# Encoder layer: the gate's half of eight output-projection tiles moved beside attention units 4 to 7

## The edit

The first eight tiles of the projection (block 0, rows 0 to 7) are split in two. Their eight matmuls with `mixG` are computed in units 4 to 7 (from step 139 on, two tiles a unit, eight matmuls in ten steps, every 16 steps) in bank 7 between the groups of the spatial gating, and VectorE adds the result to `h`. Their eight matmuls with `mixA` stay in unit 9 and behind, where such a tile now takes 14 steps; the other tiles of block 0 take 17, those of block 1 16, and a tile's last three steps hold no matmul. Each weight tile of the eight is loaded as two halves, and the weight slots are renumbered to fit.

```diff
-        wsrc += [wo_d[t] for t in range(16)] * 2 + [wo_d[t] for t in OJ]
+        wsrc += [wo_d[t][:, 1024:2048] for t in range(8)] + [wo_d[t][:, 0:1024] for t in range(8)] + [wo_d[t] for t in range(8, 16)]
+        wsrc += [wo_d[t] for t in range(16)] + [wo_d[t] for t in OJ]
...
-        FILL = (0, 0, 0, 1, 1, 1, 2, 1, 1, 1, 2, 1, 1, 1, 2, 1)
-        proj = [(b, j, n) for b in range(2) for j in range(16) for n in range(16)]
+        halves = {}
+        for j in range(8):
+            for n, t_ in enumerate((0, 1, 2, 4, 5, 6, 8, 9)):
+                halves[4 * 32 + 11 + 16 * j + t_] = (j, n)
         fills = {}
...
+        s_ = 9 * 32 + 6
+        tiles = [(b, j) for b in range(2) for j in range(16)][:30]
+        for b, j in tiles:
+            s_ += 4 * ((b, j) == (1, 0))
+            ns = list(range(8 if b == 0 and j < 8 else 0, 16))
+            twice, skip = ((), (2, 5, 8, 11)) if len(ns) == 8 else ((3, 8) if b == 0 else (3, 7, 11), ())
+            for t_ in range(15):
+                take = 0 if t_ in skip else 2 if t_ in twice else 1
+                if ns:
+                    fills[s_] = [(b, j, n) for n in ns[:take]]
+                    ns = ns[take:]
+                    s_ += 1
+            assert not ns
+            s_ += 3
...
+            def project_half(j, n):                 # TensorE
+                kc = n + 8
+                if n == 0:
+                    weight(WOH + j)
+                    pe.wait_ge(*bank7[0][0].at(bank7[0][1]))
+                    pe.wait_ge(*d_m.at(("mix", 7)))
+                m = mm(ps[:, 7, 0:NB], wt(WOH + j)[:, kc, :], mixG[:, n, 0:NB], n == 0, n == 7)
+                if n == 7:
+                    m.then_inc(*pe_w.mark(("half", j)))
+                    used(WOH + j, pe_w, ("half", j))
+                    bank7[0] = (d_h, ("half", j))
...
                 if s < NSTEP:
                     scores(s)
+                if s in halves:
+                    project_half(*halves[s])
...
+            def project_half(j):                    # VectorE
+                hd = h[:, j, 0:NB]
+                ve.wait_ge(*pe_w.at(("half", j)))
+                if j % 2 == 0:
+                    ve.wait_ge(*h_in[j // 2].at("first"))
+                tt(hd, hd, ps[:, 7, 0:NB], ALU.add).then_inc(*d_h.mark(("half", j)))
...
             for s in range(NSTEP + LAG):
                 u, hs = s // 32, s % 32
+                if s in halves and halves[s][1] == 7:
+                    project_half(halves[s][0])
```

More of the change, by code:

```diff
@@ L224, in h2 @@
             return h[:, j, 0:1024].rearrange("p (a b) -> p a b", a=2)
-        WK, WV, WKR, WQ, WO, WFF = 0, 6, 14, 28, 40, 88
+        WK, WV, WKR, WQ, WOH, WO, WFF = 0, 6, 14, 28, 40, 48, 96
         wsrc = [wk_d[t] for t in range(2, 8)]
@@ L251, in build @@
         NWT = len(wsrc)
-        MID = (0, 6, 1, 2, 7, 3, 4, 8, 5, 0, 9, 6, 1, 10, 2, 7, 11, 3, 4, 12, 8, 5, 0, 9, 6)
+        MID = (2, 6, 3, 4, 7, 5, 0, 8, 1, 2, 9, 6, 3, 10, 4, 7, 11, 5, 0, 12, 8, 1, 2, 9, 6)
         def wslot(n):
-            if n < 60:
+            if n < 68:
                 return n % 6
-            if n < 85:
-                return MID[n - 60]
-            return (n - 84) % 6 if n < WG + 6 else n - WG
+            if n < 93:
+                return MID[n - 68]
+            return n % 6 if n < WG + 6 else n - WG
         WOFF = [ZW + i * 4096 for i in range(6)] + [Z3 + i * 4096 for i in range(8)] + [Z4 + 20480 + i * 4096 for i in range(2)]
@@ L359, in build @@
         FILL = (0, 0, 0, 1, 1, 1, 2, 1, 1, 1, 2, 1, 1, 1, 2, 1)
-        proj = [(b, j, n) for b in range(2) for j in range(16) for n in range(16)]
+        halves = {}
+        for j in range(8):
+            for n, t_ in enumerate((0, 1, 2, 4, 5, 6, 8, 9)):
+                halves[4 * 32 + 11 + 16 * j + t_] = (j, n)
         fills = {}
[L362 to L368, removed]
+        s_ = 9 * 32 + 6
[12 more added lines that the diff above has]
+            s_ += 3
+        assert s_ - 3 <= NSTEP + 3, s_
+        rest = [[(1, j, n) for n in range(16)] for j in (14, 15)]
         flush = {}
@@ L642, in project @@
                 bk = obank(b, j)
-                if n == 0:
+                first = 8 if b == 0 and j < 8 else 0
+                if n == first:
                     weight(w)
@@ L652, in project @@
                 src = mixA if kc < 8 else mixG
-                m = mm(ps[:, bk, 0:NB], wt(w)[:, kc, :], src[:, kc % 8, b * NB:(b + 1) * NB], n == 0, n == 15)
+                m = mm(ps[:, bk, 0:NB], wt(w)[:, kc, :], src[:, kc % 8, b * NB:(b + 1) * NB], n == first, n == 15)
                 if n == 15:
@@ L1452, in project @@
                 ve.wait_ge(*pe_w.at((b, j)))
-                if b == 0 and j % 2 == 0:
+                if b == 0 and j < 8:
+                    ve.wait_ge(*d_h.at(("half", j)))
+                elif b == 0 and j % 2 == 0:
                     ve.wait_ge(*h_in[j // 2].at("first"))
                 tt(hd, hd, ps[:, obank(b, j), 0:NB], ALU.add).then_inc(*d_h.mark((b, j)))
+            def project_half(j):
[4 more added lines that the diff above has]
+                tt(hd, hd, ps[:, 7, 0:NB], ALU.add).then_inc(*d_h.mark(("half", j)))
             def add_square(b, j):
@@ L1657, in weight @@
                 before = max((m for m in range(n) if wslot(m) == s), default=None)
-                if s >= 6 and 60 <= n < 85 and before is None:
+                if s >= 6 and 68 <= n < 93 and before is None:
                     pl.wait_ge(*pe_s.at(32 * (11 + s) - 1))
@@ L1665, in weight @@
                 dst = V(WOFF[s], BF16, 2048) if len(src.shape) == 2 else V(WOFF[s], BF16, src.shape[1], 128)
+                if WOH <= n < WOH + 16:
+                    dst = dst[:, 1024:2048] if n < WO else dst[:, 0:1024]
                 pl.dma_start(out=dst, in_=src).then_inc(*w_in[s].mark(n, 16))
@@ L1691, in gpsimd_program @@
             pl.dma_start(out=selw, in_=sel_d).then_inc(*c_in["sel"].mark(0, 16))
-            for n in range(12, 94):
+            for n in range(12, 102):
                 weight(n)
@@ L1696, in gpsimd_program @@
                 pl.memset(hf[i][:, 0:1], 0.0).then_inc(*p_f.mark("zero" if i else None))
-            for n in range(94, WUP[34] + 8):
+            for n in range(102, WUP[34] + 8):
                 weight(n)
```

## The computation

```python
z = rms_norm(h) @ w_in                      # q, k, v, gu, gv
attn_out = diff_attention(q, k, v, ...)     # 8 heads, 128 wide: two softmaxes a head, subtracted, then a norm per head
gmlp_out = spatial_gating(gu, gv, ...)      # u * (w_s @ v + b_s), chunks of 128 positions, 8 heads
mix = jnp.concatenate([attn_out, gmlp_out], axis=-1)
h = h + mix @ w_out                         # the output projection: 2048 x 2048
h = h + conv_glu_ffn(rms_norm(h), ...)
h = h + (p @ w_ple_up) * sigmoid(rms_norm(h) @ w_ple_gate)
return rms_norm(h, g_final)
```

## Where the time went without the edit

| | before |
|---|---|
| median of 3 runs | 1927.45 us |
| profiled execution, its own time | 1925.38 us |
| its span, slowest core | 1923.8 us |
| TensorE (PE) busy | 1872.5 us, 97% |
| VectorE (DVE) busy | 977.2 us, 51% |
| ScalarE (ACT) busy | 770.7 us, 40% |
| PE's share of the chain that ended last | 95% |

### Profiler output for the unedited kernel

The page is one execution under the profiler, slowest core; times in us unless marked ns, Lnnn a source line. Parts: engine busy times, 40 slices in busy tenths (PEclk is TensorE's granted clock), DMA queues, the critical chain, the costliest instruction groups (busy, mean ns, idle before and its releaser), DMA issues.

```text
span 1923.8 us, 34057 instructions; the slowest of 8 cores (1922.2 to 1923.8 us)
## 1 busy us (share of the span) xinstructions
PE 1872.5 (97%) x11906; PEld 1092.5 (57%) x11906; DVE 977.2 (51%) x1339; ACT 770.7 (40%) x1454; POOL 226.4 (12%) x326
## 2 busy tenths in 40 slices
PE   4999999999999999999999999999999999999996
PEld 1444455655556666666666545666644666644555
DVE  2655231326765555546666413666621566634567
ACT  4622201008999999853222100222200222233665
POOL 5610000000000000010000000000000000001232
PEclk9999999999999999999999999999999999999998
DMA  9882163643115456684444444444445564445613
GB/s 230 213 162 44 17 113 56 103 76 74 31 28 110 88 94 97 111 135 73 74 75 76 76 79 77 77 77 78 73 72 83 77 107 75 68 77 91 105 46 131
DMA packets 62914, 170.67 MB, mean 89 GB/s; under 512 B 9120, under 2 KB 23840, under 8 KB 62624
## 3 DMA queue, kind: packets, MB, share of 16 engines
q0 software_dynamic: 35136, 125.65, 41.6%
q1 hardware_dynamic: 26320, 41.54, 8.1%
q10 hardware_dynamic: 1296, 1.31, 0.2%
HBM read 279.42 MB, written 8.39 MB: 150 GB/s over the span
## 4 chain that ended last, share of the span: by engine, by line
PE 95%; DMA 2%; DVE 1%; issue 1%; ACT 1%; POOL 0%; DVEq 0%; SPq 0%; ACTq 0%; POOLq 0%
PE ps L394 95%; DMA big<-xo 1%; DVE big L1140 1%; DMA big<-wv 1%; ACT big L846 0%; POOL big L1675 0%; DVE big L1143 0%; DVE big L1149 0%; ACT L846 0%; SPq L1726 0%; DVEq L1831 0%; SPq L1719 0%; DVEq L1610 0%; DVEq L1609 0%; POOL big L1666 0%
## 5 line engine op out<-in xcount | busy, mean ns | idle before, releaser
L394 PE MATMUL ps<-big 128*128 128x342 bf16 (+4 forms) x11906 | 1872.5, 325 | 40.5 <-DMA big<-wk 11.9
L394 PEld LDWEIGHTS ps<-big 128*128 128x128 bf16 (+1 forms) x11906 | 1092.5, 98 | 819.8 <-issue 93.8
L846 ACT ACTIVATE big<-big 128x1024 f32<-128x1024 f32 (+11 forms) x550 | 414.2, 779 | 867.9 <-DVE big L1140 682.5
L1140 DVE TENSOR_TENSOR big<-big 128x342 f32<-128x342 f32 (+10 forms) x402 | 282.2, 712 | 167.6 <-ACT big L846 143.2
L1143 DVE SCALAR_TENSOR_TENSOR big<-big 128x1024 f32<-128x1024 f32 (+3 forms) x252 | 271.9, 1079 | 150.6 <-ACT big L846 138.1
L1140 DVE TENSOR_TENSOR big<-ps,big 128x1026 f32<-128x1026 f32 (+6 forms) x247 | 201.9, 836 | 255.9 <-PE ps L394 242.6
L846 ACT ACTIVATE big<-ps 128x342 bf16<-128x342 f32 (+1 forms) x816 | 310.9, 516 | 7.3 <-PE ps L394 2.2
L1140 DVE TENSOR_TENSOR big<-big,ps 128x342 f32<-128x342 f32 (+1 forms) x96 | 82.8, 865 | 273.4 <-PE ps L394 273.4
L846 ACT ACTIVATE big<-ps,big 128x512 bf16<-128x512 f32 (+1 forms) x74 | 47.3, 641 | 214.7 <-PE ps L394 214.7
L1666 POOL DMA_DIRECT2D big<-wup x88 | 46.5, 528 | 543.5 <-PE ps L394 509.3
L1666 POOL DMA_DIRECT2D big<-wo x48 | 25.4, 530 | 410.2 <-PE ps L394 394.6
(11 more groups left out here) (26 smaller groups left out, 74.5 us busy)
## 6 DMA issues: line engine op xcount, KB each, us to landing
big<-wup POOLq DMA_DIRECT2D x88, 512.0 KB, 5.6
big<-wo POOLq DMA_DIRECT2D x48, 512.0 KB, 5.8
big<-wdn POOLq DMA_DIRECT2D x32, 480.0 KB, 5.5
big<-xa SPq DMA_DIRECT2D x24, 512.0 KB, 5.8
big<-xo SPq DMA_DIRECT2D x16, 512.0 KB, 10.3
big<-wg POOLq DMA_DIRECT2D x16, 512.0 KB, 12.8
big<-wdn POOLq DMA_DIRECT2D x16, 448.0 KB, 5.2
y<-big SPq DMA_DIRECT2D x32, 192.0 KB, 2.3
```

The lines of the kernel that those rows point to most:

```text
L394: return pe.matmul(out, lhsT=lhsT, rhs=rhs, start=start, stop=stop)
L846: return ac.activation(out=out, in_=in_, func=func, **kw)
L1140: return ve.tensor_tensor(out=out, in0=a, in1=b, op=op)
```

## Expected

ScalarE was taken to set the pace in units 1 to 8, TensorE from unit 9 on. A 5.5 us gain against about 4 us cost, net about 1.5 to 2 us less, gave 1925.6 us, range 1920.5 to 1930.5.

## On the chip

The kernel now needs 1.0% more time.

| | before | after |
|---|---|---|
| undisturbed runs | 1925.31 to 1928.03 us | 1947.40 and 1950.42 us |
| ratio to before, 95% interval | | 1.0105 [1.0059, 1.0150] |
| profiled execution, its own time | 1925.38 us | 1947.40 us |
| its span, slowest core | 1923.8 us | 1945.8 us |
| PE busy | 1872.5 us | 1874.7 us |

The kernel became slower by about 20 us. Two further runs of the changed kernel, with one die at a granted clock of 0.95 and 0.82, are left out of the ratio.

What follows compares the result with a forecast made beforehand.

Steps and rivals of the forecast that it cites:

- I take half of this as hidden by the four score banks: Units with added halves: half of TensorE's 1.2 us wait for bank 7 hidden, leaving 0.6 us a unit.
- the wait of the odd halves behind the split: Odd halves' add stands behind the row split on VectorE, so TensorE waits some 1.2 us for bank 7 before step 8.
- the 0.6 us of the sum: Unhidden half of the bank 7 wait, counted with 0.7 us in three to four units, about 4 us cost.
- the sentence on the slower side: Strongest way to slower: bank 7 wait twice a unit, nothing hidden, 0.7 + 2.4 us in four units, 12 us, so 1934 us.
- 1.7 us free in a unit: Units 1 to 8: TensorE's estimated slack, 1.7 us in a unit of 13.7 us, stated before spatial gating.
- 0.7 us each: Units with added halves: sixteen matmuls, 2.4 us, enter 1.7 us free; 0.7 us a unit counted as cost.
- The gain: From unit 9 on: 5.5 us saved by lighter projection steps, 3.7 us plus 1.8 us.
- the first term: First 112 steps of the projection: fall from 496 to about 463 ns, ScalarE needing some 460, giving 3.7 us.
- The second term: Next 140 steps of the projection: 0.09 matmul lighter, giving 1.8 us.

## Review

### Why the prediction was wrong

The prediction said 1925.6 us, practically no change, in a range of 1920.5 to 1930.5; the changed kernel took 1947.40 and 1950.42 us, about 20 us or 1% more than before.

**The main cause: bank 7, handed to and fro between two users through VectorE, with nothing of it hidden.** In units 4 to 7 the halves (the eight moved matmuls of a tile) and the groups of the spatial gating share one PSUM bank. After each half VectorE must add it to `h` before the next spatial group may start, and must take the spatial group out before the next half may. VectorE does its work in program order, and the adds stand behind other work: the split of the attention's row sums (odd halves) or the combination of the two softmaxes (even halves). From the end of unit 3 to that of unit 8 (counted from VectorE's copies of a unit's attention sums) the attention took 86.3 us in place of 69.0: TensorE's idle time rose by 12.3 us and its busy time by 5.0 us. TensorE's waits for the eight adds were 9.0 us in the trace, and with the adds, and so these waits, left out, the stretch took 77.1 us, 9.2 us less: none of the waiting was hidden. With the adds kept and only two of a half's eight matmuls, it still took 82.4 us.

**The step that failed first: "I take half of this as hidden by the four score banks".** The forecast found the wait of the odd halves behind the split (1.2 us; 1.36 us measured), and then put half of it away. Four score banks let ScalarE go on for a while, but while TensorE waited for bank 7 it ran no other matmul: the values' matmuls behind the wait start late, so do the row sums, the split that follows from them, and the next add. Followed back through the trace of 500 to 530 us, the waits form one chain: row sums, split, add, spatial group, its eviction, then TensorE's matmuls up to the row totals, ScalarE's work on these, combination, add, spatial group, its eviction, and TensorE's matmuls up to the next row sums. So the waits add up: 1.36 + 0.31 + 0.86 + 0.31 us in a unit against the 0.6 us of the sum. The even half behind the combination (0.86 us) was only in the sentence on the slower side. That sentence named the mechanism rightly, "the wait for bank 7 comes twice a unit and nothing of it is hidden", and put it, with the added matmuls, at 12 us; measured were 17.3.

The Trainium skill's "Perfetto Trace Analysis", section "Matmuls", advises that independent matmul groups rotate through different PSUM banks, so that the evacuation of one overlaps the next group's matmuls; by that, two groups that alternate in one bank pay for every evacuation. The trace agrees: each spatial group behind a half waited 0.85 to 1.00 or 1.36 us. The Trainium skill's "PSUM — Partial Sum Buffer", section "Engine vs sequencer instructions", calls VectorE's queue strictly first in, first out. The trace agrees here too: with the adds moved ahead of the split and the combination, an add waited 3.47 us at the queue's head, and the combination behind it began 1.6 us after ScalarE had finished its input.

**TensorE's free time was too large by one group.** "1.7 us free in a unit", said to be before spatial gating, was used without taking the gating off. The groups by form of the kernel before, in a window of one unit (513.13 to 526.9 us), have it:

```profile
L394 PE MATMUL ps<-big 128*128 128x128 bf16 x8 | 0.8, 218 | 0.0
```

About 0.9 us was free by the forecast's figure (1.1 us by its rows, whose 300 matmuls and row sums leave 8.4 of 60 us, 1.9 us in a unit). Into this went 16 matmuls of 0.149 us (2.4 us): an estimate of 1.3 to 1.5 us over, 5 to 6 us in four units, where the sum had 0.7 us each. The 5.0 us more of busy time are near it.

**The gain failed at the tiles' places.** The forecast took 5.5 us for units 9 to 23 from mean rates: 3.7 us for the 112 steps of the shortened tiles, 1.8 us for the 140 steps of the tiles behind them. Tiles of 14 and 17 steps replaced those of 16, and it gave their new places no price. In the changed kernel tiles end at ever new steps of a unit, where the tile's add stands behind VectorE's longer chains, and TensorE waits up to 1.6 us for the bank (six waits, 5.1 us, from 600 to 720 us): the stretch grew from 244.1 to 247.6 us. With all tiles put back to 16 steps, beginning where they began before, and nothing else altered, it took 237.5 us, so the schedule had cost 10.1 us. Some 7 us of these lie up to the end of unit 16, where the waits are. The other 3.2 us lie in units 17 to 23, where TensorE is idle for 0.7 us only; what cost the time there stays open.

That the 6.6 us saved with 16 steps are near the 5.5 us forecast is in part luck. The mechanism of the first term was right: four units with half the projection fell from 16.4 us to 14.7 us, which is the 460 ns a step read for ScalarE. But they gave 6.5 of the 6.6 us, where 3.7 us were forecast for them: the pace before was 508 ns a step (244.1 us for 480 steps) and not 496, and 128 steps were lightened in place of 112. The second term, 1.8 us, no run shows: in the changed kernel the lost time covers it, and with 16 steps no tile behind the eight is lightened.

**The sum as measured:** +17.3 us in units 4 to 8 and +3.5 us in units 9 to 23 make 20.8 us; the profiled span grew by 22.0, of which 1.3 us came before the attention's first sums, where cores of one run differ by more than that. With the add of the halves moved ahead and the 16 steps restored together, +12.9 and -6.6 us, the kernel took 1.0028 times the time of before, 5.4 us more. The waits for the spatial eviction are 2.6 us of the first stretch in the trace, but no run left them out, and none gave the halves a bank of their own.

### What to carry to other kernels

Before moving matmuls into an engine's spare time, ask for the bank they write: if it changes hands with another user, follow each handover through the evicting engine's program order, and count it whole wherever the next wait follows from it. A mean rate tells what a lighter schedule can give; whether it does depends on where in the period each eviction falls, so keep the period that the other work was placed around, or give the new places a price. Take the small groups off the slack before spending it.

### What the runs showed that was not expected

Moving the add ahead of the work that delayed it brought only 4.3 us of 17.3, because the add, waiting at the head of VectorE's in-order queue, delayed all behind it: TensorE's waits for the add of an even half (0.86 us) were exchanged for waits of 1.49 us for the next spatial eviction. And the adds with their waits cost nearly the same, 9.2 and 9.9 us, with sixteen added matmuls a unit and with four: where the waits closed into a loop between engines, TensorE got nothing back from the time that it had to spare.
